# Threshold search of an expert-choice router: affinities turned round, compare and count in one operation

**Trace summary.** One profiled execution on the slowest core, in us unless ns is written; L12 is line 12 of the kernel. 1 busy time (PEld: TensorE's weight loads), 2 busy tenths in 40 slices (PEclk: granted clock), 3 DMA queues, 4 the chain that ended last, 5 costly groups with the idle time before them and its releaser, 6 DMA issues. The chain is left out here.

```text
span 3696.4 us, 52649 instructions
## 1 busy us (share of the span) xinstructions
PE 3125.3 (85%) x19831; PEld 2724.5 (74%) x19831; DVE 1934.6 (52%) x4013; ACT 1164.2 (31%) x2012; POOL 654.8 (18%) x900
## 2 busy tenths in 40 slices
PE   8679999975887788898689942999999999999990
PEld 1367788864666677787568832999999999999990
DVE  3531213224444488788534457566666566666644
ACT  0531224311333322222123301344444444444422
POOL 3013400014444100022101100012111111211102
PEclk9689999996889766557689955999999999999995
DMA  7334522216777210111133323556655555665528
GB/s 273 127 109 149 172 73 89 76 57 140 151 158 153 89 51 29 52 44 37 42 103 116 113 115 105 171 181 185 197 175 180 183 183 183 185 197 175 177 81 313
DMA packets 350119, 497.80 MB, mean 135 GB/s; under 512 B 98403, under 2 KB 239755, under 8 KB 348397
## 3 DMA queue, kind: packets, MB, share of 16 engines
q1 hardware_dynamic: 251615, 376.04, 31.2%
q0 software_dynamic: 24336, 85.48, 8.2%
q10 hardware_dynamic: 74000, 34.10, 4.5%
HBM read 387.07 MB, written 108.72 MB: 134 GB/s over the span
## 5 line engine op out<-in xcount | busy, mean ns | idle before, releaser
L2463 DVE TENSOR_TENSOR ex_wlow<-ex_w,ex_whigh 128x2048 fp32r<-128x2048 f32 x192 | 440.1, 2292 | 159.3 <-ACT ex_whigh L2403 159.1
L2403 ACT ACTIVATE ex_whigh<-ex_w 128x2048 fp32r<-128x2048 f32 x192 | 367.0, 1912 | 253.5 <-DMA ex_w<-in_w_up 142.0
L2291 PE MATMUL ex_Y<-ex_hs_high,ex_whigh 128*128 128x272 f32 x1024 | 302.2, 295 | 17.1 <-DVE ex_hs_low L2479 17.1
L2291 PE MATMUL ex_G<-ex_xs_high,ex_whigh 128*128 128x272 f32 x1024 | 300.9, 294 | 2.7 <-DVE ex_xs_low L2447 2.7
L2293 PE MATMUL ex_G<-ex_xs_high,ex_wlow 128*128 128x272 f32 x1024 | 297.1, 290 | 0.0
L2291 PE MATMUL ex_U<-ex_xs_high,ex_whigh 128*128 128x272 f32 x1024 | 296.7, 290 | 0.0
L2293 PE MATMUL ex_Y<-ex_hs_high,ex_wlow 128*128 128x272 f32 x1024 | 296.4, 289 | 0.0
L2293 PE MATMUL ex_U<-ex_xs_high,ex_wlow 128*128 128x272 f32 x1024 | 296.4, 289 | 0.0
L2292 PE MATMUL ex_G<-ex_xs_low,ex_whigh 128*128 128x272 f32 x1024 | 295.2, 288 | 0.0
L2292 PE MATMUL ex_U<-ex_xs_low,ex_whigh 128*128 128x272 f32 x1024 | 294.8, 288 | 0.0
L2292 PE MATMUL ex_Y<-ex_hs_low,ex_whigh 128*128 128x272 f32 x1024 | 294.6, 288 | 0.0
(11 more groups left out here) (361 smaller groups left out, 7749.7 us busy)
## 6 DMA issues: line engine op xcount, KB each, us to landing
ex_w<-in_w_gate SPq DMA_DIRECT2D x64, 1024.0 KB
ex_w<-in_w_up SPq DMA_DIRECT2D x64, 1024.0 KB
ex_w<-in_w_down SPq DMA_DIRECT2D x64, 1024.0 KB
wada<-in_ada_w SPq DMA_DIRECT2D x12, 2048.0 KB, 8.2
hg_rows<-hg_pool_rows SPq DMA_DIRECT2D x68, 256.0 KB, 3.0
at_k_high<-key_parts SPq DMA_DIRECT2D x64, 256.0 KB, 4.1
hg_pool_rows<-hp_res POOLq DMA_DIRECT2D x34, 384.0 KB, 2.8
hp_w<-in_w_in SPq DMA_DIRECT2D x48, 256.0 KB
```

What stands on the lines that cost most here:

```text
L2291: nc.tensor.matmul(out, wh, xh, start=start, stop=False)
L2403: nc.scalar.activation(h, v, ACT.Copy).then_inc(s_high, 1)
L2463: nc.vector.tensor_tensor(l, v, h, ALU.subtract).then_inc(s_low, 1)
```

**Timings so far.**

| what | us |
|---|---|
| median of three runs | 3701.32 |
| the profiled execution | 3698.1 |
| its span | 3696.4 |
| outside the span | 1.7 |
| `choose`, first instruction to the first of `experts` | 2151.8 to 2278.3, 126.5 |
| the 30 rounds in it, first candidate to last threshold | 2152.0 to 2211.7, 59.7 |
| busy: PE / DVE / ACT / POOL, share of the span | 85% / 52% / 31% / 18% |

**Computes.**

```python
def _expert_choice_ffn(u, w_router_l, w_gate_l, w_up_l, w_down_l):
    B, N, D = u.shape
    cap = EC_CAPACITY_FACTOR * N // N_EXPERTS
    aff = jax.nn.softmax(jnp.einsum('bnd,de->ben', u, w_router_l).astype(jnp.float32), axis=1)
    gate, idx = lax.top_k(aff, cap)
    xs = jax.vmap(lambda ub, ib: ub[ib])(u, idx)
    ...
```

**Modification.** The search is done on affinities that are turned round. Three f32 transposes on TensorE give `affT`, 128 partitions x 256 columns, in which partition p holds expert p mod 16 and an eighth of the latent tokens (tiles 0 to 7 in columns 0 to 127, tiles 8 to 15 in columns 128 to 255), and `affC`, 16 partitions x 128 columns, with one expert and all context tokens per partition. `thr`, `cand` and `inc` become [128, 2], column 0 latent and column 1 context, each partition with its own expert's thresholds. A round has two `tensor_scalar` operations that compare against a per-partition scalar and write the count of hits with `accum_out`, one of 128x256 and one of 16x128, instead of two compares; and two f32 matmuls of one column each instead of 17 bf16 ones of 16 columns: `same` [128, 128] adds over the eight partitions of an expert, `spread` [16, 128] gives the context count times 16 to them. Then `inc`, `thr` and the next `cand` follow as before, now two columns wide, and `cand` at the end of a round.

`same` and `spread` are made at the head of the stage from two more GpSimd iotas, which are ahead of the other fills, by five operations on VectorE; two more copy the transposes from PSUM. TensorE's wait for `s_cst` moves behind the search, and `sixteen` goes. Behind the last round `thr` is spread over 128x2x128 (`thrB`), transposed twice, and copied to `thr_all` [128, 32], in the layout that the compares behind the search have as before.

```diff
             @block.gpsimd
             def _(pool):
+                nc.gpsimd.iota(ei[:, :], [[0, HALF], [1, E_N]], base=0, channel_multiplier=0)
+                nc.gpsimd.iota(pe_i[:, :], [[0, 1]], base=0, channel_multiplier=1).then_inc(s_k, 1)
                 nc.gpsimd.memset(zero[:, :], 0.0).then_inc(s_z, 1)
                 nc.gpsimd.memset(one[:, :], 1.0)
-                nc.gpsimd.memset(sixteen[:, :], float(CAP_LAT // CAP_CTX))
                 nc.gpsimd.memset(before[:, :], 1.0).then_inc(s_k, 1)
...
             @block.tensor
             def _(pe):
+                for h in range(2):
+                    nc.tensor.transpose(pt[:, h * P:h * P + P], g.aff[:, h * HALF:h * HALF + HALF, :].rearrange("p t e -> p (t e)"), g.ident[:, :])
+                nc.tensor.transpose(pt[0:E_N, 2 * P:3 * P], g.aff[:, CTX_TILE, :], g.ident[:, :]).then_inc(s_row, 1)
+                for r in range(BITS):
+                    pe.wait_ge(s_hit, r + 1)
+                    nc.tensor.matmul(pc[:, 0:1], same[:, :], cnt[:, 0:1], start=True, stop=True, skip_group_check=True)
+                    nc.tensor.matmul(pc[:, 1:2], spread[:, :], cnt[0:E_N, 1:2], start=True, stop=True, skip_group_check=True).then_inc(s_cnt, 1)
+                pe.wait_ge(s_wide, 1)
+                for c in range(2):
+                    last = nc.tensor.transpose(pt[:, c * P:c * P + P], thrB[:, c, :], g.ident[:, :])
+                last.then_inc(s_all, 1)
                 pe.wait_ge(s_cst, 1)
-                for r in range(BITS + 1):
-                    pe.wait_ge(s_m, r + 1)
-                    for t in range(LAT_TILES):
-                        nc.tensor.matmul(pc[:, 0:E_N], one[:, :], mask[:, t, :], start=(t == 0), stop=(t == LAT_TILES - 1),
-                                         skip_group_check=True)
-                    nc.tensor.matmul(pc[:, E_N:2 * E_N], sixteen[:, :] if r < BITS else one[:, :], mask[:, CTX_TILE, :], start=True,
-                                     stop=True, skip_group_check=True).then_inc(s_cnt, 1)
...
+                dve.wait_ge(s_k, 1)
+                nc.vector.tensor_copy(ej[:, :], ei[:, :])
+                link(nc.vector.tensor_scalar(pe_i[:, :], pe_i[:, :], E_N - 1, None, ALU.bitwise_and))
+                link(nc.vector.tensor_copy(pe_f[:, :], pe_i[:, :]))
+                link(nc.vector.tensor_scalar(same[:, :], ej[:, :], pe_f[:, 0:1], None, ALU.is_equal))
+                link(nc.vector.tensor_scalar(spread[:, :], same[0:E_N, :], float(CAP_LAT // CAP_CTX), None, ALU.mult))
                 link(nc.vector.memset(thr[:, :], 0))
+                link(nc.vector.memset(cand[:, :], 1 << (BITS - 1)))
+                dve.wait_ge(s_row, 1)
+                link(nc.vector.tensor_copy(affT[:, :], pt[:, 0:2 * P]))
+                link(nc.vector.tensor_copy(affC[:, :], pt[0:E_N, 2 * P:3 * P]))
+                level = cand[:, :].bitcast(F32)
                 for r in range(BITS):
                     bit = 1 << (BITS - 1 - r)
-                    link(nc.vector.tensor_scalar(cand[:, :], thr[:, :], bit, None, ALU.bitwise_or))
-                    if r >= 1:
-                        dve.wait_ge(s_cnt, r)
-                    compare(mask, cand, ALU.is_ge).then_inc(s_m, 1)
+                    nc.vector.tensor_scalar(hit[:, :], affT[:, :], level[:, 0:1], 0.0, ALU.is_ge, ALU.add, accum_out=cnt[:, 0:1])
+                    nc.vector.tensor_scalar(hitC[:, :], affC[:, :], level[0:E_N, 1:2], 0.0, ALU.is_ge, ALU.add,
+                                            accum_out=cnt[0:E_N, 1:2]).then_inc(s_hit, 1)
                     dve.wait_ge(s_cnt, r + 1)
-                    link(nc.vector.tensor_scalar(inc[:, :], pc[:, 0:2 * E_N], CAP_LAT - 0.5, float(bit), ALU.is_ge, ALU.mult))
+                    link(nc.vector.tensor_scalar(inc[:, :], pc[:, 0:2], CAP_LAT - 0.5, float(bit), ALU.is_ge, ALU.mult))
                     link(nc.vector.tensor_tensor(thr[:, :], thr[:, :], inc[:, :], ALU.bitwise_or))
-                compare(mask, thr, ALU.is_gt).then_inc(s_m, 1)
-                compare(eq, thr, ALU.is_equal).then_inc(s_m, 1)
+                    if r + 1 < BITS:
+                        link(nc.vector.tensor_scalar(cand[:, :], thr[:, :], bit >> 1, None, ALU.bitwise_or))
+                nc.vector.tensor_copy(thrB[:, :, :], thr[:, :].bitcast(F32).unsqueeze(2).to_broadcast([P, 2, P])).then_inc(s_wide, 1)
+                dve.wait_ge(s_all, 1)
+                link(nc.vector.tensor_copy(thr_all[:, :].rearrange("p (c e) -> p c e", c=2), pt[:, 0:2 * P].rearrange("p (c x) -> p c x", c=2)[:, :, 0:E_N]))
+                compare(mask, thr_all, ALU.is_gt).then_inc(s_m, 1)
+                compare(eq, thr_all, ALU.is_equal).then_inc(s_m, 1)
```

More of the change, by code:

```diff
@@ L2025, in choose @@
     with Mem(nc) as m:
[L2026 to L2029, removed]
+        HALF = LAT_TILES // 2
+        affT, affC = m.sb("ch_aff_rows", [P, 2 * P]), m.sb("ch_aff_ctx", [E_N, P])
+        hit, hitC = m.sb("ch_hit", [P, 2 * P], BF16), m.sb("ch_hit_ctx", [E_N, P], BF16)
+        cnt = m.sb("ch_cnt", [P, 2])
+        thr, cand, inc = (m.sb("ch_" + x, [P, 2], I32) for x in ("thr", "cand", "inc"))
+        same, spread = m.sb("ch_same", [P, P]), m.sb("ch_spread", [E_N, P])
+        ei, ej, pe_i, pe_f = m.sb("ch_ei", [P, P], I32), m.sb("ch_ej", [P, P]), m.sb("ch_pi", [P, 1], I32), m.sb("ch_pf", [P, 1])
+        thrB, thr_all = m.sb("ch_thr_wide", [P, 2, P]), m.sb("ch_thr_all", [P, 2 * E_N])
+        one, before = m.sb("ch_one", [P, P], BF16), m.sb("ch_before", [P, P], BF16)
         mask, eq, chosen = (m.sb("ch_" + x, [P, TILES, E_N], BF16) for x in ("mask", "eq", "chosen"))
@@ L2037, in choose @@
         rowf = m.sb("ch_rowf", [P, 3, E_N])
-        pc, pp = m.ps("ch_pc"), m.ps("ch_pp")
+        pc, pp, pt = m.ps("ch_pc"), m.ps("ch_pp"), m.ps("ch_pt")
         pl = [m.ps(f"ch_pl{i}") for i in range(2)]
@@ L2041, in choose @@
         s_k, s_cst, s_m, s_cnt, s_d, s_pre, s_oh, s_l, s_le = map(sem, ("k", "cst", "m", "cnt", "d", "pre", "oh", "l", "le"))
+        s_row, s_hit, s_wide, s_all = map(sem, ("row", "hit", "wide", "all"))
         zero = m.sb("ch_zero", [P, D])
@@ L2061, in _ @@
                                allow_small_or_imprecise_dtypes=True).then_inc(s_k, 1)
-                pool.wait_ge(s_k, 2)
+                pool.wait_ge(s_k, 3)
                 nc.gpsimd.affine_select(out=before[:, :], in_=before[:, :], compare_op=ALU.is_ge, fill=0.0, base=-1,
@@ L2067, in _ @@
             def _(pe):
-                pe.wait_ge(s_cst, 1)
-                for r in range(BITS + 1):
-                    pe.wait_ge(s_m, r + 1)
-                    for t in range(LAT_TILES):
-                        nc.tensor.matmul(pc[:, 0:E_N], one[:, :], mask[:, t, :], start=(t == 0), stop=(t == LAT_TILES - 1),
-                                         skip_group_check=True)
-                    nc.tensor.matmul(pc[:, E_N:2 * E_N], sixteen[:, :] if r < BITS else one[:, :], mask[:, CTX_TILE, :], start=True,
-                                     stop=True, skip_group_check=True).then_inc(s_cnt, 1)
+                for h in range(2):
[9 more added lines that the diff above has]
+                last.then_inc(s_all, 1)
+                pe.wait_ge(s_cst, 1)
+                pe.wait_ge(s_m, 1)
+                for t in range(LAT_TILES):
+                    nc.tensor.matmul(pc[:, 0:E_N], one[:, :], mask[:, t, :], start=(t == 0), stop=(t == LAT_TILES - 1),
+                                     skip_group_check=True)
+                nc.tensor.matmul(pc[:, E_N:2 * E_N], one[:, :], mask[:, CTX_TILE, :], start=True,
+                                 stop=True, skip_group_check=True).then_inc(s_cnt, 1)
                 for r, x in enumerate((eq, chosen)):
-                    pe.wait_ge(s_m, BITS + 2 + r)
+                    pe.wait_ge(s_m, 2 + r)
                     nc.tensor.matmul(pp[:, 0:ALL], before[:, :], x[:, :, :].rearrange("p t e -> p (t e)"), start=True, stop=False,
@@ L2106, in _, with compare @@
                 aff_l, aff_c = g.aff[:, 0:LAT_TILES, :], g.aff[:, CTX_TILE, :]
-                def compare(dst, thresholds, op):
-                    f = thresholds[:, :].bitcast(F32)
+                def compare(dst, f, op):
                     nc.vector.tensor_tensor(dst[:, 0:LAT_TILES, :], aff_l, f[:, 0:E_N].unsqueeze(1).to_broadcast([P, LAT_TILES, E_N]), op)
```

**Predicted.** No engine bounds the search; it is a serial chain across engines. Rounds +16.7, work behind the search +1.3 and head +1.2 sum to +19.2 us: 3717.3 on the profiled execution, 3720.5 on the median; range 3708 to 3731.

**Outcome.** About level: a run takes 0.47% more time than it did.

The changed kernel took 3710.96 us in the median of seven runs (3706.43 to 3722.15), the kernel before 3694.75 in seven: a ratio of 1.0047, 95% interval 1.0031 to 1.0064. Timed again, five times and beside other kernels, it took 3720.18 against 3696.06, a ratio of 1.0062 (1.0049 to 1.0076). It is slower, by 17 to 23 us by the two ratios.

What follows compares the result with a forecast made beforehand.

Steps and rivals of the forecast that it cites:

- The clock: TensorE's granted clock: 0.50, the 1.2 GHz level, through the whole search, and fewer matmuls take nothing from it.
- Latent hit 484 ns: Each round's 128x256 compare-and-count on VectorE: 484 ns, 0.41 us of the chain after overlap; 355 kept as the other end.
- Rival A: Both hits on VectorE stream two columns a cycle despite the accumulator: a round 0.19 us shorter, 3715 us; chance 0.12.
- Context hit 350 ns: Each round's 16x128 compare-and-count on VectorE: 350 ns; with overlap, accumulator read and the way to TensorE, 0.40 us.
- Accumulator reads of 0.08: Reads behind VectorE's hits: 0.08 us each, the following operation starting with the read; the last is on the chain.
- Rival D: Each accumulator read waits for its hit's full end and holds the next: a round 0.33 us longer, 3730 us; chance 0.13.
- TensorE's step 1.09 against 0.67: Each round, first weight load to `inc`: two f32 matmuls as four pairs, 1.09 us against 0.67 for 17 bf16 ones.
- B (short passes): One-column f32 products or their loads go at half the pitch: 0.30 us less a round, 3711 us; chance 0.08.
- C (cheap loads): Weights of `same` and `spread` load as cheaply as bf16: TensorE's step 0.32 us instead of 1.09, 3697 us; chance 0.07.
- `inc`, `thr`, `cand` 0.56: Each round's three small VectorE operations at two columns: 0.185 us each, 0.56 against 0.66.
- A round 2.46: One search round as the sum of its steps: 2.46 us against 1.89 to 1.90, thirty times 0.555 giving +16.7 us.
- Head +1.2: Stage start before the first round: 0.4 us gained to 2.7 lost if GpSimd's fills hold VectorE; middle taken, +1.2 us.

**Why the prediction was right.**

Forecast 3720.5 us, +19.2 on the profiled execution; measured 3710.96 and then 3720.18, with +21.9 in the stage. The difference is what was forecast; the absolute time stood on a median of three runs, 3701.32, and four more brought it to 3694.75. So 6.6 of the 9.5 us by which the first measurement missed are the base and no part of the mechanism, and that the second came within 0.3 us of the forecast is luck: there the base was 3696.06 and the difference 24.1. Point by point:

- *No engine bounds the search, and it counts one for one.* Shown by the table: twelve kernels with stages between 112.7 and 148.4 us, and the six that were timed besides the changed one all follow within their intervals.
- *The clock.* 0.50 throughout in both, as said.
- *Latent hit 484 ns.* Measured 479. The 484 goes by 1.04 ns a column; with the 1.07 that the same sentence reads off the compares it would have been 490. Rival A, the fast mode, fell; without the accumulator the operation does run at 354 ns, the 355 that was kept as the other end.
- *Context hit 350 ns.* Measured 329. Some 20 ns over: a hit of 16 columns has 211, so a column costs 1.05 ns and the fixed part is 194, not 217. Whether that comes from the 16 partitions or from the form is not shown.
- *Accumulator reads of 0.08 that hold nothing.* Measured 0.08 and 0.07, and the following hit starts with the read. Rival D fell.
- *TensorE's step 1.09 against 0.67.* Measured 1.14. The router's f32 pairs were the right row for the sum, and rivals B (short passes) and C (cheap loads) fell with it. Its parts came out otherwise: the starts are not 0.21 apart but 0.165, 0.35 and 0.17, 0.68 in all for 0.63 forecast, and from the last load to `inc` it is the 0.46 that was forecast. The 0.05 that is missing is more than covered by a cost that I had ruled out in a sentence: that `spread` has only 16 rows "hardly helps". It harms, by 0.09; without it the forecast would have been 0.04 too high, as the first pair is shorter than a pair in a stream. Two misses of opposite sign lie behind the close hit.
- *`inc`, `thr`, `cand` 0.56.* Measured 0.59: the durations sum to 0.49 where 0.47 was taken, and the gap behind each is 0.035, not 0.03.
- *A round 2.46.* Measured 2.53: the term was 0.07 too small (0.05 of it TensorE's step, 0.03 the small operations, less 0.01 in the hits), and times 30 that is the 2.1 us by which the sum missed the search. This is the largest miss.
- *Head +1.2,* the middle of -0.4 and +2.7. Measured +1.7: `ej` held once, `spread` held until the last iota. One part of the reasoning was off: I wrote that one-column operations pass GpSimd's fills, and here the one-column `pe_i` took 0.79 us. It ended just behind `ej` (2141.67), so it may only have queued behind it; in the kernel with late fills it took 0.15. That a narrow integer operation can be held is shown by the `cand` of 749 ns above.
- *Tail +1.3.* Measured +1.3.
- *Slips in the sums.* By the prediction's own numbers the two ends of the head, 0.4 gained and 2.7 lost, give 3719 to 3722 and not 3717 to 3724, and rival B, 0.30 less a round, gives +10.2 and not +9.7. Neither changes the range or the forecast.

The rule of the Trainium skill that spoke against the price (page TensorE: Matmul & The Clock Gate, section "LDWEIGHTS (loading the stationary operand)", P / 1.2 ns, 107 for 128 columns) does not hold for an f32 product here: from its first load to the next product's are 0.37 to 0.52 us. For bf16 the load row is 104 ns long, near the page's figure, but the loads of the kernel before follow each other every 0.03.

What the forecast missed altogether is how near a better version was. It weighed whether the change gains, and not which of its terms is there by accident: the f32 type of three small tiles was worth 24 us of stage, more than the whole loss.

**What to carry to other kernels.**

In a chain that runs from engine to engine, count the fixed cost of every link and not the work: 17 cheap matmuls under one wait can be shorter than two dear ones. Ask of each operand what type its values need: counts up to 256 are exact in bf16, and here an f32 product came as two matmuls, each with its own weight load, so that the step of two products was 1.14 us instead of 0.34. A fused count was paid by the plain form's double rate and a second instruction, 0.21 us a round. Signal each result when it is there, so that the next engine works beside the rest.

**What the runs showed of the hardware that I had not expected.**

- A change of the stationary matrix's rows between two f32 products, 128 to 16, costs 0.09 us per round (0.52 against 0.37 between the products' first loads, of which the loads behind give 0.05 back); filling the rest with zeros is faster.
- GpSimd's fills lengthened a 16x128 `tensor_scalar` from 0.21 to 1.58 us, and the accumulator form of 128x256 not at all (0.48 in both). An integer `tensor_scalar` of two columns went from 0.17 to 0.75 us beside an iota.
- `scalar_tensor_tensor` with two bit operations on integers takes 161 ns at two columns and 191 at 32, as long as the `tensor_tensor` alone of the two operations that it stands for (162 and 192).
